# Moving the compressed queries' products in among the differential queries' heads, in an eight-core encoder layer on Trainium2

**Trace summary.** One profiled execution on the slowest core, in us unless ns is written; L12 is line 12 of the kernel. 1 busy time (PEld: TensorE's weight loads), 2 busy tenths in 40 slices (PEclk: granted clock), 3 DMA queues, 4 the chain that ended last, 5 costly groups with the idle time before them and its releaser, 6 DMA issues.

```text
span 2454.7 us, 45576 instructions; the slowest of 8 cores (2449.3 to 2454.7 us)
## 1 busy us (share of the span) xinstructions
PE 2391.6 (97%) x18050; PEld 1585.6 (65%) x18100; DVE 1235.8 (50%) x2162; ACT 989.8 (40%) x1457; POOL 137.7 (6%) x228
## 2 busy tenths in 40 slices
PE   5999998999999999999999999999999999999997
PEld 2444455777777777666666666666666666666665
DVE  5565575444444444353333335764466356636655
ACT  3424674778888776121111347220122012102233
POOL 0000012000000000000000000000000000000002
PEclk9999999999999999999999999999999999999999
DMA  9412122000001002274647631444345344454443
GB/s 228 140 38 52 35 52 46 9 9 7 8 5 35 9 6 53 58 126 84 129 85 163 122 52 18 78 79 81 65 78 89 66 70 77 86 94 73 75 80 138
DMA packets 39375, 171.92 MB, mean 70 GB/s; under 512 B 3840, under 2 KB 11392, under 8 KB 30976
## 3 DMA queue, kind: packets, MB, share of 16 engines
q0 software_dynamic: 29376, 131.94, 31.3%
q1 hardware_dynamic: 9792, 37.07, 4.5%
HBM read 292.53 MB, written 8.39 MB: 123 GB/s over the span
## 4 chain that ended last, share of the span: by engine, by line
PE 95%; DMA 2%; DVE 1%; issue 1%; ACT 0%; POOL 0%; DVEq 0%; ACTq 0%; POOLq 0%
PE ps L793 25%; PE ps L805 13%; PE ps L671 9%; PE ps L613 8%; PE ps L465 7%; PE ps L586 5%; PE ps L690 5%; PE ps L678 5%; PE ps L426 4%; PE ps L594 2%; PE ps L596 2%; DMA wdva<-wflat 2%; PE ps L396 2%; PE ps L529 1%; PE ps L558 1%; PE ps L702 1%
## 5 line engine op out<-in xcount | busy, mean ns | idle before, releaser
L793 PE MATMUL ps<-h,wslg 128*128 128x342 bf16 (+1 forms) x4224 | 615.8, 308 | 0.0
L793 PEld LDWEIGHTS ps<-h,wslg 128*128 128x128 bf16 x4224 | 409.8, 97 | 205.0
L974 ACT ACTIVATE pT<-ps 128x768 bf16<-128x768 f32 (+1 forms) x576 | 418.4, 740 | 78.8 <-PE ps L596 41.3
L1096 ACT ACTIVATE cbuf<-ubuf,cst 128x1025 f32<-128x1025 f32 x88 | 109.3, 1242 | 550.9 <-DVE ubuf L1128 550.9
L805 PE MATMUL ps<-aT,wslg 128*128 128x342 bf16 (+3 forms) x1848 | 270.0, 308 | 0.0
L805 PEld LDWEIGHTS ps<-aT,wslg 128*128 128x128 bf16 x1848 | 179.1, 97 | 89.7
L671 PE MATMUL ps<-hA,wslg 128*128 128x342 bf16 (+1 forms) x1440 | 224.2, 308 | 0.0
L613 PE MATMUL ps<-dv,pT 128*128 128x129 bf16 (+1 forms) x2304 | 194.8, 220 | 1.6
L613 PEld LDWEIGHTS ps<-dv,pT 128*128 128x128 bf16 (+1 forms) x2304 | 157.4, 105 | 43.8 <-issue 10.7
L671 PEld LDWEIGHTS ps<-hA,wslg 128*128 128x128 bf16 x1440 | 139.6, 97 | 69.4
L586 PE MATMUL ps<-dqm,dk 128*128 128x384 bf16 (+1 forms) x768 | 175.3, 310 | 6.0 <-DVE cqn L1306 3.8
(11 more groups left out here) (239 smaller groups left out, 2788.6 us busy)
## 6 DMA issues: line engine op xcount, KB each, us to landing
wslg<-wflat POOLq DMA_DIRECT2D x103, 512.0 KB, 5.1
wslg<-wflat POOLq DMA_DIRECT2D x23, 1024.0 KB, 12.1
wslg<-wflat POOLq DMA_DIRECT2D x28, 704.0 KB, 6.3
xst<-xkv SPq DMA_DIRECT2D x16, 1024.0 KB, 7.7
wsl<-wflat POOLq DMA_DIRECT2D x11, 1024.0 KB, 9.7
xa<-xq SPq DMA_DIRECT2D x2, 2050.0 KB, 17.3
xb<-xq SPq DMA_DIRECT2D x2, 2050.0 KB, 16.5
wxkv<-wflat POOLq DMA_DIRECT2D x4, 1024.0 KB, 21.2
```

The costliest lines, as they stand in the source:

```text
L793: m = pe.matmul(ps[:, b, 0:n], lhsT=wv[:, kc, :], rhs=h3[:, kc, c0:c0 + n], start=kc == 0, stop=kc == KC - 1)
L974: act.activation(out=pT[:, u % 4, :, 0:n], in_=ps[:, u % 2 * 2:u % 2 * 2 + 2, 0:n], func=AF.Exp, scale=float(64.0 ** -0.5 if kind == "d" e ...
```

**Starting point.**

- time, median of 3 runs: 2457.16 us (2454.38 to 2742.99)
- the profiled execution's own time: 2456.28 us
- span of its slowest core: 2454.7 us (others from 2449.3 us)
- TensorE matmul busy, whole span: 2391.6 us (97%)
- VectorE, ScalarE, GpSimd busy: 50%, 40%, 6%
- first dq matmul, first cq matmul start: 335.02 us, 390.91 us
- 355 to 360 us (dq tiles): TensorE, VectorE, ScalarE busy: 5.00, 4.22, 3.92 us
- 395 to 400 us (cq tiles): the same: 5.00, 0.24, 1.47 us
- granted clock, 415 to 425 us: 1.00
- granted clock, 425 to 430 us, 430 to 435 us, 435 to 440 us: 0.59, 0.73, 1.00

**Reference program.**

```python
z = h @ w_in
c_q, c_kv, k_pe, dq, dk, dv, gate_logits = split(z)
q = (rms_norm(c_q, g_q_norm) @ w_uq).reshape(b, s, MLA_HEADS, 192)   # c_q: 512 wide
dq = apply_rope(dq.reshape(b, s, 16, 64), cos_d, sin_d)              # 8 heads, two halves of 64 each
dk = apply_rope(dk.reshape(b, s, 16, 64), cos_d, sin_d)
```

**Change tried.** The 12 cq tiles and the three norm sums are placed among the dq tiles by one list that all three engines follow. The load order of the weights changes with it: both cq blocks before the last dq block. The rotary scratch of the queries is its own, smaller tile; the squares and the reciprocal roots of the norm have one buffer instead of two, so the squares of a group wait for the sum of the one before. The first weights of the attention heads have semaphores of their own, and the memsets of `vm` and `qp` move behind the last dq tile and the third head-weight load. The bank rotation starts at bank 4.

```diff
+def query_steps():
+
+    steps = [("dq", h, g) for h in range(5) for g in range(3)] + [("cq", 0, cc) for cc in range(4)]
+    steps += [("dq", 5, 0), ("sum", 0), ("dq", 5, 1), ("dq", 5, 2)] + [("cq", 1, cc) for cc in range(4)]
+    steps += [("cq", 2, 0), ("sum", 1), ("cq", 2, 1), ("cq", 2, 2), ("cq", 2, 3), ("dq", 6, 0), ("sum", 2)]
+    return steps + [("dq", 6, 1), ("dq", 6, 2)] + [("dq", 7, g) for g in range(3)]
...
-    blocks += [(("dq", b), "w_in", 0, KC, C_DQ + b * 256, 256) for b in range(4)]
+    blocks += [(("dq", b), "w_in", 0, KC, C_DQ + b * 256, 256) for b in range(3)]
     blocks += [(("cq", b), "w_in", 0, KC, C_CQ + b * 256, 256) for b in range(2)]
+    blocks += [(("dq", 3), "w_in", 0, KC, C_DQ + 768, 256)]
...
+    WM = [signal("head_weights_in%d" % i, 16) for i in range(3)]
...
-    n4_rstd = at(B + 136000, "n4_rstd", [128, 2, 384], F32)
-    n4_sq = at(B + 139840, "n4_sq", [128, 2, 4, 384], BF16)
+    ropeq = at(B + 136000, "ropeq", [128, 2, 768], F32)
+    n4_sq = at(B + 142144, "n4_sq", [128, 4, 384], BF16)
+    n4_rstd = at(B + 203456, "n4_rstd", [128, 384], F32)
...
-            every = list(range(8))
+            every = [4, 5, 6, 7, 0, 1, 2, 3]
...
+            for step, i, j in [(*what, 0)[:3] for what in query_steps()]:
+                if step == "dq":
+                    c0, n = QG[j]
+                    roped(R_DQ + i * 3 + j, ("dq", i // 2), i % 2 * 128, 128, c0, n, lambda kc, c0, n: hA[:, kc, c0:c0 + n])
+                elif step == "cq":
+                    c0, n = QA[i]
+                    loaded(("cq", j // 2))
+                    wv = weights(("cq", j // 2), KC, 256)
+                    b = bank_of["cq", i, j] = turn_of(every)
...
+                    emptied[b] = (DVE, ("cqn", i, j))
+                else:
+                    n = QA[i][1]
+                    b = bank_of["n4", i] = turn_of(every)
+                    for kc in range(4):
+                        pw.wait_ge(ACT.sem, ACT.at("n4", "sq", i, kc))
+                        m = pe.matmul(ps[:, b, 0:n], lhsT=ones[:, :], rhs=n4_sq[:, kc, 0:n], start=kc == 0, stop=kc == 3)
...
+            for step, i, j in [(*what, 0)[:3] for what in query_steps()]:
+                if step == "dq":
+                    r = R_DQ + i * 3 + j
+                    rope_in(r, bank_of["rope", r], 128, QG[j][1], ropeq, 384)
+                elif step == "cq":
+                    n = QA[i][1]
+                    aw.wait_ge(MM.sem, MM.at("cq", i, j))
+                    aw.wait_ge(DVE.sem, DVE.at("rope", R_DK + 31))
+                    if i:
+                        aw.wait_ge(MM.sem, MM.at("n4", "sum", i - 1))
+                    act.activation(out=n4_sq[:, j, 0:n], in_=ps[:, bank_of["cq", i, j], 0:n],
+                                   func=AF.Square).then_inc(ACT.sem, ACT.up("n4", "sq", i, j))
+                else:
+                    w = n4_rstd[:, 0:QA[i][1]]
+                    aw.wait_ge(DVE.sem, DVE.at("n4", "w2", i))
...
+            for step, i, j in [(*what, 0)[:3] for what in query_steps()]:
+                if step == "dq":
+                    c0, n = QG[j]
+                    r = R_DQ + i * 3 + j
+                    rope(r, bank_of["rope", r], 128, n, cos_lo[:, c0:c0 + n], sin_lo[:, c0:c0 + n], ropeq, 384,
+                         (dqm[0:64, i, 0, c0:c0 + n], dqm[64:128, i, 1, c0:c0 + n]))
+                elif step == "sum":
+                    c0, n = QA[i]
+                    w = n4_rstd[:, 0:n]
+                    vw.wait_ge(MM.sem, MM.at("n4", "sum", i))
+                    if i:
+                        after("cqn", i - 1, 3)
+                    tt(w, ps[:, bank_of["n4", i], 0:n], rstd_q[:, c0:c0 + n], ALU.mult, "n4", "w", i)
...
                 if name == ("uq", 0):
                     ow.wait_ge(MM.sem, MM.at("cq", 2, 3))
+                if name == ("ukv", 1):
+                    ow.wait_ge(MM.sem, MM.at("rope_full", R_DQ + 23))
                     ow.wait_ge(POOL.sem, POOL.at("dqm_zero"))
                     pool.memset(vm[:, :, 128:129], 1.0).then_inc(POOL.sem, POOL.up("vm_ones"))
```

More of the change, by code:

```diff
@@ L254, in _program @@
     ob, oa = dqm[:, :, 0, :], dqm[:, :, 1, :]
-    n4_rstd = at(B + 136000, "n4_rstd", [128, 2, 384], F32)
-    n4_sq = at(B + 139840, "n4_sq", [128, 2, 4, 384], BF16)
+    ropeq = at(B + 136000, "ropeq", [128, 2, 768], F32)
+    n4_sq = at(B + 142144, "n4_sq", [128, 4, 384], BF16)
+    n4_rstd = at(B + 203456, "n4_rstd", [128, 384], F32)
     cqn = at(B + 127744, "cqn", [128, 4, Q], BF16)
     qpt = at(B + 136000, "qpt", [128, 2, 384], F32)
-    qpa = at(B + 139072, "qpa", [128, 384], BF16)
+    qpa = at(B + 145280, "qpa", [128, 384], BF16)
     do = at(B + 139840, "do", [128, 2, 3, 130], F32)
@@ L331, in ccol @@
         return cst[:, c0:c0 + n]
-    rings = {"ckv": (4, wckv, WCKV), "dva": (4, wdva, WDVA), "dvb": (1, wdvb, WDVB), "wsl": (3, wsl3, W), "wslm": (3, wslm, W), "wslg": (4, wsl, W), "wsl0": (2, wsl0, W0), "xq": (2, wxq, WXQ), "xkv": (2, wxkv, WXKV),
+    rings = {"ckv": (4, wckv, WCKV), "dva": (4, wdva, WDVA), "dvb": (1, wdvb, WDVB), "wsl": (3, wsl3, W), "wslm": (3, wslm, WM), "wslg": (4, wsl, W), "wsl0": (2, wsl0, W0), "xq": (2, wxq, WXQ), "xkv": (2, wxkv, WXKV),
              "xo": (1, wxo, WXO), "wda": (1, wda, WDA), "wdb": (1, wdb, WDB), "wdc": (2, wdc, WDC)}
@@ L476, in _ @@
             pw.wait_ge(DVE.sem, DVE.at("h_halo"))
[L477 to L484, removed]
-                    for kc in range(KC):
[L486 to L499, removed]
@@ new lines, in _ @@
+            for step, i, j in [(*what, 0)[:3] for what in query_steps()]:
[7 more added lines that the diff above has]
+                    b = bank_of["cq", i, j] = turn_of(every)
+                    for kc in range(KC):
+                        m = pe.matmul(ps[:, b, 0:n], lhsT=wv[:, kc, j % 2 * 128:j % 2 * 128 + 128], rhs=hq[:, kc, c0:c0 + n],
+                                      start=kc == 0, stop=kc == KC - 1)
+                    m.then_inc(MM.sem, MM.up("cq", i, j))
+                    emptied[b] = (DVE, ("cqn", i, j))
[5 more added lines that the diff above has]
+                        m = pe.matmul(ps[:, b, 0:n], lhsT=ones[:, :], rhs=n4_sq[:, kc, 0:n], start=kc == 0, stop=kc == 3)
+                    m.then_inc(MM.sem, MM.up("n4", "sum", i))
+                    emptied[b] = (DVE, ("n4", "w", i))
@@ L831, in copy, with rope_in @@
                 act.activation(out=out, in_=in_, func=AF.Copy).then_inc(ACT.sem, ACT.up(*event))
-            def rope_in(r, b, np_, n, t):
+            def rope_in(r, b, np_, n, t, half):
                 aw.wait_ge(MM.sem, MM.at("rope_full", r))
@@ L838, in rope_in @@
                 for p in range(0, np_, 32):
-                    a = act.activation(out=t[p ^ 32:(p ^ 32) + 32, r % 2, 768:768 + n], in_=ps[p:p + 32, b, 0:n], func=AF.Copy)
+                    a = act.activation(out=t[p ^ 32:(p ^ 32) + 32, r % 2, half:half + n], in_=ps[p:p + 32, b, 0:n], func=AF.Copy)
                 a.then_inc(ACT.sem, ACT.up("rope_in", r))
@@ L934, in _ @@
             for g, (c0, n) in enumerate(KG):
-                rope_in(R_KPE + g, bank_of["rope", R_KPE + g], 64, n, ropet)
+                rope_in(R_KPE + g, bank_of["rope", R_KPE + g], 64, n, ropet, 768)
             for h in range(8):
                 for g, (c0, n) in enumerate(KG):
[L938 to L941, removed]
+                    rope_in(R_DK + h * 4 + g, bank_of["rope", R_DK + h * 4 + g], 128, n, ropet, 768)
             def lnexp(nm, g, b, n, out, dn):
@@ L949, in lnexp @@
                 act.activation(out=out, in_=out, func=AF.Exp, scale=-0.5).then_inc(ACT.sem, ACT.up(nm, "rstd", g))
[L951 to L966, removed]
@@ new lines, in _ @@
+            for step, i, j in [(*what, 0)[:3] for what in query_steps()]:
[13 more added lines that the diff above has]
+                    aw.wait_ge(DVE.sem, DVE.at("n4", "w2", i))
+                    act.activation(out=w, in_=w, func=AF.Ln, bias=ccol(CS_EPS1),
+                                   scale=float(1.0 / 512)).then_inc(ACT.sem, ACT.up("n4", "ln", i))
+                    aw.wait_ge(ACT.sem, ACT.at("n4", "ln", i))
+                    act.activation(out=w, in_=w, func=AF.Exp, scale=-0.5).then_inc(ACT.sem, ACT.up("n4", "rstd", i))
@@ L1155, in tables, with rope @@
                 wrap("for_cos")
-            def rope(r, b, np_, n, cos_ap, sin_ap, t, out):
-                t_, u_ = t[0:np_, r % 2, 0:n], t[0:np_, r % 2, 768:768 + n]
+            def rope(r, b, np_, n, cos_ap, sin_ap, t, half, out):
+                t_, u_ = t[0:np_, r % 2, 0:n], t[0:np_, r % 2, half:half + n]
                 if r > 1:
@@ L1282, in _ @@
             for g, (c0, n) in enumerate(KG):
-                rope(R_KPE + g, bank_of["rope", R_KPE + g], 64, n, *key_tables(g, c0, n, 64), ropet,
+                rope(R_KPE + g, bank_of["rope", R_KPE + g], 64, n, *key_tables(g, c0, n, 64), ropet, 768,
                      kpe[0:64, c0:c0 + n])
@@ L1287, in _ @@
```

(11 more changed lines are left out.)

**Forecast.** TensorE was taken to bound the kernel, with the same matmuls and only its waits changing: 12.3 us against 6.8, 5.5 us more, plus 1 us for the clock. Forecast 2463.5 us, between 2456.5 and 2469.5.

**Outcome.** About level: a run takes 0.39% more time than it did.

The changed kernel took 2465.9 us, median of ten runs, against 2456.24 us for the kernel before on the same terms: 9.7 us more. The ratio is 1.0039, with a 95% interval of 1.0028 to 1.0049: slower, by less than half a per cent. (Some runs of either kernel were disturbed for reasons that lie outside it, and are left out of the ratio, not out of the medians.)

What follows compares the result with a forecast made beforehand.

Steps and rivals of the forecast that it cites:

- the clock: TensorE's granted clock: two gaps may be followed by a lower stretch, up to 3 us lost each; 1 us added.
- The compressed queries' weights come late: First cq load, behind the zeroing of dqm: block there at 373.4 us, dq tiles end at 370.0, 3.4 us wait.
- The norm is met behind a rotation: VectorE and ScalarE meet sums behind the dq rotation: TensorE waits 2.4 us after sum 0, 4.3 after sum 2.
- The first Exp: Start of attention: first Exp queues behind the last dq tile's copies, 2.2 us.
- The sum of waits: TensorE's waits on its path to the end: 12.3 us against 6.8, or 5.5 us more.
- The old waits of 1.75 and 3.81 us: TensorE idling in the kernel before for cqn writes that free banks; the change removes them.
- the case that nothing replaces the old waits: Strongest opposite case: cq block lands in time, sums met earlier, waits at attention's start go; 2451 us.

Runs made afterwards that it cites:

- both edits: Changed kernel with zeroing of dqm behind the cq loads and norm steps of sums 0 and 2 ahead of the rotation on ScalarE and VectorE: 2452.0 us, ratio 0.9980.

**Why the direction and the waits were right, and the clock was too small.**

The main cause of the 9.7 us is that the new order made TensorE wait 12.5 us in the query stage instead of 6.8, and that two of the waits brought stretches at half clock that cost another 4.3 us. With the order alone put back the kernel was level with the one before (ratio 1.0003), and with the two causes of the new waits removed, the order kept, it took 2452.0 us instead of 2465.9.

- **The compressed queries' weights come late.** The prediction said that GpSimd zeroes `dqm` for 13.9 us ahead of the load, which would be issued at about 363.3 us and be there 3.4 us too late. It was issued at 363.66 us and TensorE waited 3.77 us on the slowest core. Right. (On cores 1, 3, 5 and 7 the wait came in two parts, one for each of the two blocks, 3.0 to 3.8 us together.) With the zeroing moved behind the loads the wait was gone and the kernel took 2462.6 us.
- **The norm is met behind a rotation.** The prediction said that VectorE takes up a sum only after it has rotated the dq tile ahead of it, so that the bank of the first cq tile comes free 2.4 us and 4.3 us too late behind sums 0 and 2. The waits were 2.32 and 4.19 us. Right. With the norm steps of these two sums put ahead of the rotation on ScalarE and VectorE, they fell to none and 0.66 us, and the kernel took 2457.5 us. The Trainium skill, "PSUM — Partial Sum Buffer", section "Engine vs sequencer instructions", says that the queues of ScalarE and VectorE are strictly first in, first out; the trace agrees, with a sum matmul started at 417.10 us and read at 421.41, right behind the rotation.
- **The first Exp.** The prediction put 2.2 us between the last tile and the first Exp, for the copies ahead of it in ScalarE's queue. From the first score matmul at 436.16 to the first Exp at 438.33 it is 2.2 us. Right.
- **The sum of waits.** 12.3 us was forecast against 6.8; it is 3.77 + 2.32 + 4.19 + 2.17 = 12.5. So 5.7 us of the 9.7 are waits.
- **The clock is the term that was mis-sized.** The prediction added 1 us for it. With the waits removed, the four cq tiles took 10.43 us and the last four dq tiles 9.31 us (start to start of what follows); in the changed kernel they took 386.36 - 374.26 = 12.10 and 436.16 - 424.22 = 11.94 us. That is 1.7 + 2.6 = 4.3 us. The prediction had said itself that two gaps may bring such a stretch, with up to 3 us lost each, where one was, and then weighed that down to 1 us. Both came, behind 3.77 and 4.19 us of idle time, as one had behind 3.81 us in the kernel before. And the one at the start of attention did not go in exchange: it came again behind the wait of 2.30 us there (clock 0.67 from 440 to 445 us), so there were three where one was. Waits of 5.7 us and the clock's 4.3 make 10.0, and the stage grew by 10.1 us (93.0 to 103.1). The forecast of 2463.5 us was 2.4 us short of the 2465.9 measured. Its error is larger than that: it started from 2457 us, the kernel before in three runs, and so forecast 6.5 us more, where 9.7 were measured. That the start lay 0.8 us above the 2456.24 of ten runs was luck for the final figure.
- **What the new order did gain.** The old waits of 1.75 and 3.81 us went as forecast. With the zeroing behind the loads and the norm steps ahead of the rotation, the stage takes 89.0 us instead of 93.0; of its waits 0.66 us for a bank and 2.4 us before the first Exp are left. The whole kernel then takes 2452.0 us, near the 2451 us that the prediction gave for the case that nothing replaces the old waits.
- **The smaller scratch and single norm buffers** had no place in the forecast sum, and rightly: with the old order put back and these kept, the stage took 93.1 to 93.2 us instead of 92.8 to 93.0.

**What to carry to other kernels.**

When work is moved between tiles of another kind, follow each resource that it holds (here a PSUM bank, until the last write of a norm) through the in-order queue of every engine on the way to its release, not only through TensorE's; the best place in TensorE's order can be the wrong place in VectorE's, and the two orders need not be the same. Look also at what else stands in the queue that issues the loads: a zeroing of 13.9 us that cost nothing when the load was early cost 3.8 us of waiting when the load was wanted sooner. A wait of some 4 us on TensorE should be priced with the half-clock stretch behind it: here 1.7 and 2.6 us on the slowest core, and from 1.3 to 2.9 us over the eight cores of the changed kernel and of the one with only the zeroing moved.

**What the runs showed of the hardware that was not expected.**

Whether a wait of 2.3 us lowers the clock is not fixed by its length. Behind the same wait of 2.32 us on the same five tiles the clock stayed at 1.00 on core 6 of the changed kernel and was 0.66 over 5 us on core 3 of the kernel with the zeroing moved. Among the cores of this latter kernel the five tiles ran at full clock on cores 1 and 5 (12.36 us) and took 14.0 us on the six others. In the changed kernel they took 14.03 us on cores 1, 3 and 5 and 12.35 us or 12.36 us on the five others. On cores 1, 3, 5 and 7 of the changed kernel the load wait had come in two parts of 1.4 to 2.2 us each, and no stretch at half clock followed either; on cores 0, 2, 4 and 6 it came as one wait of 3.5 to 3.8 us, and there the stretch followed. Here the rows of core 1 (first) and core 3 of the kernel with the zeroing moved, same stretch:

```profile
390.00:395.00 5.00, 5.00 (x33) 2.98 (x31) 3.99 (x9) 2.51 (x6) 0.00 (x0) 1.00 0.82 162
...
390.00:395.00 5.00, 5.00 (x22) 2.54 (x21) 4.67 (x10) 2.66 (x6) 0.00 (x0) 0.66 0.92 182
```

Eleven matmuls fewer begin in the same 5 us. What decides it was not tried. So the stages of that kernel's cores differ (96.6 to 99.5 us), while with both edits, where the longest wait in the query tiles is 0.66 us, all eight cores agree within 0.1 us (89.0 to 89.1).

The clock had only two levels wherever a stretch was read in steps of 1 us and did not straddle a change: 1.00 and 0.50. This agrees with what the Trainium skill, "TensorE: Matmul & The Clock Gate", section "What's actually happening", states of two states at 1.2 and 2.4 GHz.
